# A four-layer decoder trunk on eight cores: the 16 sample columns join the first of five column blocks

## The diff under test

The sample columns become columns 0 to 15 of `xT`, `hT` and `wk`, and the prompt moves up by 16. The blocks are now 400 (16 sample and 384 prompt columns), 512, 512, 384 and 256 wide and are walked from left to right. There are still five blocks, and five matmuls to a piece of weights. In block 0 the operations that treat prompt and sample alike (the matmuls, the squares, silu and the products) run once over both; the ones that need the gate, scale or shift of each token run apart, the small ones ahead of the wide one.

```diff
-        self.blocks = [Block(512 * b, 512, 512) for b in range(SEQ // 512)] + [Block(SEQ, NS, 0)]
-        self.SB = self.NB - 1
-        self.order = [self.SB] + list(range(self.SB))
+        widths = (NS + 384, 512, 512, 384, 256)
+        self.blocks = [Block(sum(widths[:b]), n) for b, n in enumerate(widths)]
+        self.order = list(range(len(widths)))
...
     def norm_b(i, wh, b):                      # ScalarE
             for c in range(8):
                 sh = mod[:, i % 2, 24 * wh + c, 0:1]
+                if blk.sample:
+                    w.wait_ge(*sg.hs_new.at(i, wh, c))
+                    act.copy(out=hT[:, c, 0:NS], in_=hs32[:, c, :]).then_inc(...)
+                w.wait_ge(*sg.t_new.at(i, wh, c, b))
+                act.activation(out=hT[:, c, blk.p0:blk.p0 + blk.n_p], in_=tmp[:, q, blk.off:blk.n], ...)
...
     def x_update(kind, i, m, b, oc, p):        # VectorE
             if blk.sample:
-                dve.tensor_tensor(out=t16b[:, oc % 2, :], in0=ps[:, p, n_p:n_p + NS], in1=g[:, 1:17], ...)
-                dve.tensor_tensor(out=xT[:, oc, SEQ:SEQ + NS], in0=t16b[:, oc % 2, :], ...)
-            else:
-                dve.scalar_tensor_tensor(out=xT[:, oc, span(b)], in0=ps[:, p, 0:blk.n], scalar=g[:, 0:1], ...)
+                dve.tensor_tensor(out=t16b[:, oc % 2, :], in0=ps[:, p, 0:NS], in1=g[:, 1:17], ...)
+                dve.tensor_tensor(out=xT[:, oc, 0:NS], in0=t16b[:, oc % 2, :], ...)
+            xp_ = xT[:, oc, blk.p0:blk.p0 + blk.n_p]
+            dve.scalar_tensor_tensor(out=xp_, in0=ps[:, p, blk.off:blk.n], scalar=g[:, 0:1], in1=xp_, ...)
```

More of the change, by code:

```diff
@@ L141, with __init__ @@
 class Block:
-    def __init__(self, c0, n, n_p):
-        self.c0, self.n, self.n_p = c0, n, n_p
-        self.sample = n > n_p
+    def __init__(self, c0, n):
+        self.c0, self.n = c0, n
+        self.sample = c0 == 0
+        self.off = NS if self.sample else 0
+        self.n_p = n - self.off
+        self.p0 = c0 + self.off
 class Cfg:
@@ L154, in __init__, with block_of, cols @@
         self.TOK = SEQ + NS
-        self.blocks = [Block(512 * b, 512, 512) for b in range(SEQ // 512)] + [Block(SEQ, NS, 0)]
-        self.NB = len(self.blocks)
-        self.SB = self.NB - 1
-        self.order = [self.SB] + list(range(self.SB))
+        widths = (NS + 384, 512, 512, 384, 256)
+        self.blocks = [Block(sum(widths[:b]), n) for b, n in enumerate(widths)]
+        assert sum(widths) == self.TOK
+        self.order = list(range(len(widths)))
         self.ffn_groups = [[0, 1, 2, 3], [4, 5, 6, 7], [8, 9, 10]]
     def tiles(self, b):
-        c0 = self.blocks[b].c0
-        return list(range(c0 // 128, (c0 + self.blocks[b].n_p) // 128))
+        t0 = (self.blocks[b].p0 - NS) // 128
+        return list(range(t0, t0 + self.blocks[b].n_p // 128))
     def parts(self, b):
-        return self.tiles(b) + ["s"] * self.blocks[b].sample
+        return ["s"] * self.blocks[b].sample + self.tiles(b)
+    def block_of(self, tt):
+        return 0 if tt == "s" else next(b for b in self.order if tt in self.tiles(b))
+    def cols(self, tt):
+        return slice(0, NS) if tt == "s" else slice(NS + tt * 128, NS + (tt + 1) * 128)
 def cv_layout(DEPTH):
@@ L184, in walk @@
 def walk(p, cfg, plan):
-    order, SB = cfg.order, cfg.SB
+    order = cfg.order
     ada = {"layer": 0, "next": 0}
@@ L227, in xload @@
     def xload(b):
[L228 to L234, removed]
+        for tt in cfg.parts(b):
+            plan.xload(tt)
+            p.xload(tt)
     def norm_a(key):
@@ L267, in stage @@
                 p.pool_sample(i)
[L268 to L275, removed]
+            for tt in cfg.tiles(b):
+                plan.z(i, tt)
+                p.pool_z(i, tt)
+                if late:
                     p.pool_mix(i, late.pop())
-                    plan.last_rows(i)
-                    p.pool_last(i)
+                late.append(tt)
             if b == order[-1]:
+                p.pool_mix(i, late.pop())
+                plan.last_rows(i)
+                p.pool_last(i)
                 free(("grp", i, 0))
@@ L284, in stage @@
         def stage(b):
[L285 to L294, removed]
+            for tt in cfg.tiles(b):
+                if tt == 0:
+                    for t in range(4):
+                        load(("v", i, t))
+                plan.v(i, tt)
+                p.v_rows(i, tt)
+                late.append(tt)
+                if len(late) > 2:
+                    p.v_mix(i, late.pop(0))
         return stage
@@ L341, in final @@
     def final(b):
-        for tt in cfg.tiles(b) if cfg.blocks[b].n_p else ["s"]:
+        for tt in cfg.parts(b):
             plan.final(tt)
@@ L556, in build_program @@
     SEQ, DEPTH, NTT, TOK = cfg.SEQ, cfg.DEPTH, cfg.NTT, cfg.TOK
-    blocks, order, SB = cfg.blocks, cfg.order, cfg.SB
+    blocks, order = cfg.blocks, cfg.order
     NPOOL = (DEPTH + 1) // 2
@@ L676, in x_written @@
             return [sg.x_new.at(kind, c, b)]
-        past = []
-        if blocks[b].n_p:
-            past.append((sg.xa_new if c < 4 else sg.xv_new).at(cfg.tiles(b)[-1]))
+        past = [(sg.xa_new if c < 4 else sg.xv_new).at(cfg.tiles(b)[-1])]
         if blocks[b].sample:
@@ L693, in mix_written @@
         if i % 2:
[L694 to L700, removed]
+            return [sg.prod.at("u", i, k, b)]
+        past = [sg.wk_new.at("mix", i, "s")] if blocks[b].sample else []
+        return past + [sg.wk_new.at("mix", i, cfg.tiles(b)[-1], k // 4)]
     def tensor_program(pe):
@@ L809, in pool_z @@
             for g in range(4):
-                w.wait_ge(*sg.h_new.at(i, 0, 2 * g + 1, h_tile(tt)))
+                w.wait_ge(*sg.h_new.at(i, 0, 2 * g + 1, cfg.block_of(tt)))
                 for k in range(2):
                     ins = pe.matmul(ps[:, p + g // 2, (g % 2) * 256:(g % 2 + 1) * 256],
-                                    hT[:, 2 * g + k, tt * 128:(tt + 1) * 128], wgroups(tile)[:, g, k, :],
+                                    hT[:, 2 * g + k, cfg.cols(tt)], wgroups(tile)[:, g, k, :],
                                     start=k == 0, stop=k == 1)
@@ L853, in gmlp_prep, with v_acc @@
                 ins.then_inc(*sg.acc.up("cb", i, half))
-        def v_acc(i, tt, c0, npart):
+        def v_acc(i, tt, npart):
             p = bank(("v", i, tt), (sg.v_new, (i, tt)), (sg.v_new, (i, tt)))
@@ L859, in v_acc @@
                 for k in range(8):
-                    w.wait_ge(*sg.h_new.at(i, 0, k, h_tile(tt)))
+                    w.wait_ge(*sg.h_new.at(i, 0, k, cfg.block_of(tt)))
                     ins = pe.matmul(ps[0:npart, p + t // 2, (t % 2) * 256:(t % 2 + 1) * 256],
-                                    hT[:, k, c0:c0 + npart], wcols(("v", i, t))[:, k, :], start=k == 0, stop=k == 7)
+                                    hT[:, k, cfg.cols(tt)], wcols(("v", i, t))[:, k, :], start=k == 0, stop=k == 7)
                 if t % 2:
@@ L866, in v_rows @@
         def v_rows(i, tt):
-            v_acc(i, tt, tt * 128, 128)
+            v_acc(i, tt, 128)
         def v_mix(i, tt):
@@ L879, in v_sample @@
         def v_sample(i):
-            v_acc(i, "s", SEQ, NS)
+            v_acc(i, "s", NS)
             p = bank(("vz", i), (sg.vn_new, (i, 7)))
@@ L907, in outproj @@
                 for k in range(8):
-                    w.wait_ge(*mix_written(i, k, b))
+                    for past in mix_written(i, k, b):
+                        w.wait_ge(*past)
                     ins = pe.matmul(ps[:, p, 0:n], wcols(tile)[:, k, (oc % 2) * 128:(oc % 2 + 1) * 128],
@@ L977, in xload @@
             w.wait_ge(*sg.acc.at("xin", tt, 0))
-            act.copy(out=xT[:, 0:4, tt * 128:(tt + 1) * 128],
+            act.copy(out=xT[:, 0:4, cfg.cols(tt)],
                      in_=ps[:, p, :].rearrange("p (c n) -> p c n", c=4)).then_inc(*sg.xa_new.up(tt))
@@ L1012, in norm_b @@
             blk = blocks[b]
-            last = (sg.hs_new, (i, wh, 7)) if blk.sample else (sg.t_new, (i, wh, 7, b))
-            norm_rstd((i, wh), b, last)
+            norm_rstd((i, wh), b, (sg.t_new, (i, wh, 7, b)))
             for c in range(8):
                 sh = mod[:, i % 2, 24 * wh + c, 0:1]
[L1017 to L1027, removed]
                 if blk.sample:
                     w.wait_ge(*sg.hs_new.at(i, wh, c))
-                    act.copy(out=hT[:, c, SEQ:SEQ + NS], in_=hs32[:, c, :]).then_inc(*sg.h_new.up(i, wh, c, b))
+                    act.copy(out=hT[:, c, 0:NS], in_=hs32[:, c, :]).then_inc(*sg.h_new.up(i, wh, c, "s"))
+                q = tmp_ring.place.get((i, wh, c, b), 0)
+                w.wait_ge(*sg.t_new.at(i, wh, c, b))
+                w.wait_ge(*sg.mod_new.at(i, 24 * wh + 7))
+                act.activation(out=hT[:, c, blk.p0:blk.p0 + blk.n_p], in_=tmp[:, q, blk.off:blk.n], func=AF.Identity,
+                               bias=sh, scale=1.0).then_inc(*sg.h_new.up(i, wh, c, b))
+                if i % 2 == 0 and wh == 0 and b == order[-1]:
+                    if c == 0 and i >= 2:
```

(51 more changed lines are left out.)

2 lines of the change are left out of this document (1 added, 1 removed).

## What the kernel has to compute

```python
D_MODEL, SEQ, DEPTH, DEC_BATCH, D_FF = 1024, 2048, 4, 128, 2816   # BATCH = 8
def _run_group(x, c, ...):             # once for the prompts, once for the samples
    for i in range(DEPTH):
        sh1, sc1, g1, sh2, sc2, g2 = _adaln(c, w_ada[i], b_ada[i])   # silu(c) @ w + b
        h = _rmsnorm(x, norm_mix[i]) * (1 + sc1) + sh1
        if i % 2 == 0:                 # causal means over 2, 4, 8, 16 rows, minus h,
            out = _pool_mixer(h_ext, ...)          # grouped 256x256 product, scale, @ w_out
        else:                          # u, v = h @ w_in; layernorm(v); per chunk of 128
            out, v = _gmlp_mixer(h, ...)           # rows ws @ v + b; (u * mixed) @ w_out
        x = x + g1 * out
        h = _rmsnorm(x, norm_ffn[i]) * (1 + sc2) + sh2
        ff = (silu(h @ ffn_w_gate[i]) * (h @ ffn_w_up[i])) @ ffn_w_down[i]
        x = x + g2 * ff
    return _rmsnorm(x, norm_final), new_pool, new_v
```

## The kernel as it stood

| | before |
|---|---|
| median of 3 runs | 3058.15 us (3056.72 to 3180.16) |
| the profiled execution | 3055.7 us, its span 3054.1 us |
| busy: TensorE, VectorE, ScalarE | 2729.4, 1235.5, 731.8 us |
| mean granted TensorE clock of that core | 0.941 |
| 16-column matmuls of gate (L921), up (L927), down (L940) | 704 each |
| the same of the output product (L909), u (L897), norm sums (L764) | 256, 128, 72 |

### One profiled run, no edit

How to read it: one execution, slowest core, us unless ns; L and a number is a source line. 1 busy time by engine, 2 the same in 40 slices (tenths; PEclk the granted TensorE clock), 3 DMA queues, 4 the chain that set the end, 5 groups by cost and what they waited for, 6 DMA issues and landing times.

```text
span 3054.1 us, 47705 instructions; the slowest of 8 cores (3043.7 to 3054.1 us)
## 1 busy us (share of the span) xinstructions
PE 2729.4 (89%) x16951; PEld 1382.1 (45%) x16951; DVE 1235.5 (40%) x2759; ACT 731.8 (24%) x1396; POOL 226.6 (7%) x273
## 2 busy tenths in 40 slices
PE   1468899999978899999988799999987989999997
PEld 1344344444464344444444344444455434444443
DVE  1356323242674533323266623233376452323246
ACT  0343410101450341110144510111163051010122
POOL 2000011010001000110100010101000000000000
PEclk9579899999999999999988899999998999999996
DMA  9735363635405335444520343655412222132202
GB/s 157 127 58 86 40 83 38 82 40 79 49 1 71 42 38 75 56 63 60 68 32 1 50 57 55 74 72 63 56 22 30 29 28 42 15 56 28 35 2 110
DMA packets 247870, 165.55 MB, mean 54 GB/s; under 512 B 5267, under 2 KB 230987, under 8 KB 247610
## 3 DMA queue, kind: packets, MB, share of 16 engines
q0 software_dynamic: 238928, 137.77, 36.4%
q1 hardware_dynamic: 8714, 24.72, 2.4%
HBM read 291.39 MB, written 10.67 MB: 99 GB/s over the span
## 4 chain that ended last, share of the span: by engine, by line
PE 79%; ACT 7%; DVE 5%; issue 4%; DMA 4%; DVEq 0%; ACTq 0%; POOL 0%; SPq 0%; POOLq 0%
PE ps L940 21%; PE ps L921 20%; PE ps L927 20%; PE ps L909 7%; PE ps L897 4%; ACT hT L1021 2%; ACT sq L994 2%; PE ps L861 2%; DMA wsl<-w_ada 2%; DMA arena<-xp 2%; PE ps L953 1%; DVE tmp L1160 1%; PE ps L734 1%; DVE small L1293 1%; PE ps L812 1%
## 5 line engine op out<-in xcount | busy, mean ns | idle before, releaser
L921 PE MATMUL ps<-hT,wsl 128*128 128x512 bf16 (+1 forms) x3520 | 704.6, 339 | 15.5 <-ACT sq L1077 15.4
L927 PE MATMUL ps<-hT,wsl 128*128 128x512 bf16 (+1 forms) x3520 | 697.1, 338 | 0.3
L940 PE MATMUL ps<-wk,wsl 128*128 128x512 bf16 (+1 forms) x3520 | 643.0, 341 | 6.7 <-issue 3.9
L1354 DVE TENSOR_TENSOR wk<-ps,sq 128x512 bf16<-128x512 f32 (+1 forms) x440 | 253.6, 588 | 974.7 <-PE ps L927 961.5
L1077 ACT ACTIVATE sq<-ps 128x512 bf16<-128x512 f32 (+1 forms) x440 | 225.2, 515 | 1475.1 <-PE ps L921 1475.1
L1192 DVE SCALAR_TENSOR_TENSOR xT<-ps,mod,xT 128x512 f32<-128x512 f32 x512 | 378.6, 750 | 390.4 <-PE ps L940 299.4
L921 PEld LDWEIGHTS ps<-hT,wsl 128*128 128x128 bf16 x3520 | 300.4, 98 | 345.8 <-issue 24.1
L940 PEld LDWEIGHTS ps<-wk,wsl 128*128 128x128 bf16 x3520 | 297.0, 98 | 343.6 <-issue 21.1
L927 PEld LDWEIGHTS ps<-hT,wsl 128*128 128x128 bf16 x3520 | 300.3, 98 | 335.0 <-issue 4.3
L994 ACT ACTIVATE sq<-xT 128x512 bf16<-128x512 f32 (+1 forms) x360 | 169.1, 536 | 455.7 <-PE ps L764 303.7
L909 PE MATMUL ps<-wk,wsl 128*128 128x512 bf16 (+1 forms) x1280 | 230.8, 337 | 0.7 <-DVE wk L1255 0.7
(11 more groups left out here) (96 smaller groups left out, 1234.1 us busy)
## 6 DMA issues: line engine op xcount, KB each, us to landing
wsl<-w_ada POOLq DMA_DIRECT2D x96, 512.0 KB, 14.3
wsl<-ffn_w_gate POOLq DMA_DIRECT2D x44, 512.0 KB, 8.5
wsl<-ffn_w_up POOLq DMA_DIRECT2D x44, 512.0 KB, 10.9
wsl<-ffn_w_down POOLq DMA_DIRECT2D x44, 512.0 KB, 8.9
arena<-xp SPq DMA_DIRECT2D x16, 512.0 KB, 9.4
wsl<-gmlp_w_in POOLq DMA_DIRECT2D x16, 512.0 KB, 11.9
yp<-arena SPq DMA_DIRECT2D x16, 512.0 KB, 2.6
wsl<-pool_w_out POOLq DMA_DIRECT2D x8, 512.0 KB, 9.4
```

What stands on the lines that cost most here:

```text
L921: ins = pe.matmul(ps[:, pg, 0:n], wcols(("gate", i, t))[:, k, fc * 128:(fc + 1) * 128], hT[:, k, span(b)], start=k == 0, stop=k == 7)
L927: ins = pe.matmul(ps[:, pu, 0:n], wcols(("up", i, t))[:, k, fc * 128:(fc + 1) * 128], hT[:, k, span(b)], start=k == 0, stop=k == 7)
L940: ins = pe.matmul(ps[:, p, 0:n], wrows(tile)[:, kk % 2, oc * 128:(oc + 1) * 128], wk[:, kk, span(b)], start=kk == 0, stop=kk == nk - 1)
L1354: dve.tensor_tensor(out=wk[:, wc, span(b)], in0=ps[:, banks.place.get(("up", i, t, fc, b), 0), 0:n], in1=sq[:, sq_ring.place.get(("silu", ...
```

## A guess before measuring

TensorE was taken as the bound, busy without a break in the feed-forward stages and idle 27 of 200 us in mixer stretches. 3058 - 43 (narrow matmuls) - 28 (idle time) = 2987 us, range 2958 to 3018.

## Timing with the edit

Change in run time: -1.9%.

The changed kernel takes 3000.86 us (median of 4 runs, 2998.31 to 3002.80), 0.9813 of the time before, with a 95% interval of 0.9800 to 0.9825. Against 3058.15 us that is about 57 us, or 1.9%, less. A few executions of nearly every kernel here were disturbed and lie far above the rest; ratios, comparisons and the medians of the experiments leave them out.

The account below looks back on a forecast made before the run.

Parts of the forecast that it names:

- the larger term: All weight tiles: 2568 narrow matmuls go at some 16 ns each, 41 to 45 us, entered as 43.
- The other term: TensorE's idle time: 20 to 35 us back, a few more at start and final stage, about 28 in all.
- Its sum for the five matmuls of a piece of weights: Per weight tile on TensorE: new widths cost 5 x 2 + 867 = about 873 ns, against 888 to 890.
- The wrong step: Mixer pipeline ends: last block shrinks from 512 to 256 columns; 20 to 35 of 160 us idle come back.
- The rival: Eight mixer pipelines: extra vector instructions and block 0's sample chain add 3 to 5 us each; 3045 us; within 2%: 0.32.

## Review

### Why the prediction was right in the matmuls and wrong in the mixers

The forecast was 2987 us, and 3000.86 us was measured. The direction and the larger term, 43 us for the matmuls, held. The other term, 28 us of idle time, did not: the mixers gave nothing of it back, and a gain that the forecast had not counted, at the entry of the feed-forward stages, made up for their loss. That the total came within 14 us is in part luck.

- **The main cause: 2568 narrow matmuls were folded into wide ones. This held.** Before, each weight tile met four matmuls of 512 columns and one of 16. Starts of the narrow ones lie 24 to 25 ns apart, where 16 more columns in a wide matmul cost under 7. The prediction had 16 ns saved for each, 41 to 45 us in all. (Its sum for the five matmuls of a piece of weights, 5 x 2 + 867, gives 877 ns and not the 873 that it states, and would leave 11 to 13 ns saved. The 873 is right all the same, 55.85 us for 64 pieces: from 109 ns for 256 columns and 216 for 512 a column costs 0.418 ns, which the prediction had rounded up to 0.42.) The period of a weight tile in the feed-forward stages fell from 29.25 to 28.73 us, 16.3 ns for each narrow matmul and 42 us in all. With only 2496 narrow matmuls put back into the changed kernel, and its widths and all vector work kept, it took 3047.85 us in place of 3000.86, 19 ns each. With 1232 of them taken out of the kernel before, it took 3034.81 us, 0.9911 of that kernel's time.

- **The wrong step: the last block shrinks from 512 to 256 columns, and so 20 to 35 us of idle time in the mixers come back.** They did not. Cleared of the matmuls' part, the two gMLP mixers lost 16.2 us, the second pooling mixer 4.7 and the final stage 6.0; the start with the first pooling mixer gained 10.3. TensorE's idle time over the whole kernel went only from 327.2 to 322.0 us. Nor was the gain merely hidden by the small sample operations, which the prediction had named as the danger: with them taken out of both kernels, the two gMLP mixers went from 621.6 to 614.0 us, and 6.3 of these 7.6 us are the matmuls'. The prediction had placed the waits largely at the end of each pipeline and taken them for the last block's own. Only 7.9 of some 45 us idle in a later mixer stood there, and the timeline of the changed kernel shows the last block's norm sum still waiting 7.8 us, because ScalarE first has to finish the activations of the block two before the last, 512 wide in both kernels.

- **A gain stood where the prediction did not look: at the entry of the feed-forward stages.** TensorE ran out of banks (the places in PSUM where products are added up) there, since silu queued on ScalarE behind the activations of the last block. With 256 columns in it the idle time of these stages fell from 22.6 to 1.6 us, and 28.0 us of their time went beyond the matmuls' part. With the widths 272, 384, 384, 512 and 512 the feed-forward stages got the 28.0 us back, the other stages gave back 24.7, and the kernel took 3004.00 us. So the descending widths moved waits more than they removed them: against the wide blocks last they are worth about 3 us, not 28.

- **The rival held in part: extra vector work in block 0 holds up the mixers.** The prediction named it as the way to 3045 us, with every pipeline 3 to 5 us longer. The gMLP mixers did become longer, by 5.1 and 4.8 us, or 8.1 each beyond the matmuls' part. Three small sample operations per chunk now stand ahead of the wide one: VectorE needs 9.4 us for the norm of block 0, 4.4 without them, and the down product waits for the banks that the updates behind it free (17.0 us in three waits on the slowest core, 1.3 us before). Without the small operations the wait of 5.7 us in each gMLP mixer was gone. Taking them out shortened the two gMLP mixers by 18.2 us in the changed kernel and by 0.7 in the kernel before, so there this cost came with the change. In the start and the second pooling mixer together, what was taken out is worth 11 to 12 us in both kernels and is no part of the difference. Widths can relieve the same wait: with the wide blocks last it was 7.1 us.

- **The sum.** -42 for the matmuls, -28 at the feed-forward entries, -10 in the start, +27 in the later mixers and the final stage: -53 us by the profiles, 57 by the medians. Outside the matmuls 11 us were won where 28 were forecast, and they come from other places than forecast.

- **What stays open.** Why the start gained 10.3 us was not tried. Each narrow matmul also had a weight load of its own, so the runs show what the pair costs in the stream and not which of the two sets the 24 to 25 ns. The small operations were taken out together with ScalarE's copies of their results, so VectorE's share is shown by the waits and not by a run of its own. The small operations of the norm ahead of the pooling were taken out in no run: the second pooling mixer keeps a new wait of 5.65 us for VectorE's updates with all the others gone, which may explain its loss of 4.7 us, but no run tried it. The final stage's 6.0 us come from the widths: with the wide blocks last it took 130.7 us, as before, while taking out the small operations left it at 134.6. Which of its steps pays was not tried.

### What to carry to other kernels

A matmul of few columns in a steady stream costs its start distance, here 25 ns with its weight load, not its columns; fold it into a neighbour and count the price per piece of weights. In a pipeline of blocks a wait at the end belongs to whatever stands ahead in the queue of the engine waited for, so read which block's instructions that engine runs during the wait before crediting a narrower last block. Small operations that cost next to nothing in a block of their own (0.7 us in the gMLP mixers here) become a cost (18.2 us) when they move ahead of wide ones on an engine that frees banks. Where a gain in one stage comes with a loss in the next, compare the sum of the stages before crediting either.

### What the runs showed that was not expected

- A saving at the entry of a stage that waits for another engine is partly lost: 1232 narrow matmuls fewer gave 21.5 us in the feed-forward stages, with 6.3 us more idle time.
- The stall at the entry also costs time after it. Of the 28.0 us 21 are less idle time. The other 7 fit slower work behind the stall; how much of them it makes up over all four layers was not measured. In the first layer of the kernel before the eight wide gate matmuls behind the stall took 3.36 us from their first start to the start of the next product, 420 ns each. TensorE had been idle for 4.85 us ahead of them, and its granted clock over them was 0.50, the lower of its two levels (1.2 GHz); at 2.4 GHz such a matmul takes 216 ns. The timeline of the kernel before:

```profile
335.89 3.57 PE L921 MATMUL ps<-hT,wsl 128*128 128x512 bf16 x8 [4.85 <-ACT sq L1077]
...
339.25 2.22 PE L927 MATMUL ps<-hT,wsl 128*128 128x512 bf16 x8
```
